# Moving the eight C chunks of a Mamba-2 mixer to the head of the weight stream, behind a small load of a core's own tokens

## The diff under test

The own tokens and the three before them (x_own) get a small load of their own, first in the queue. The first chunk of weights is a load by itself; the pack of constants follows it, and the 256 token window is loaded behind the third load of weights. The eight C chunks stand at the head of the order, each with its convolution, in place of the first six wide chunks; their results are kept in a buffer of eight. The groups lose their C chunk and have 12 to 14 wide chunks. dt's sum gets a tile of its own.

```diff
-FIRST_LIGHTS = 6
-LIGHTS = [13, 13, 13, 13, 12, 12, 11, 11]
+LIGHTS = [14, 14, 14, 13, 13, 12, 12, 12]
...
-    lights(FIRST_LIGHTS)
-    add("x_split")
+    for g in range(SSD_GROUPS):
+        add("tall", g, 1, chunk=True)
+        add("convolve", g, 1)
+        if g == SSD_GROUPS // 2 - 1:
+            add("x_split")
     add("dt_split")
...
     for g in range(SSD_GROUPS):
         for f in range(FEATS):
-            add("tall", g, f, chunk=True)
-
             following = {0: (g, 2), 1: None, FEATS - 1: (g + 1, 0)}.get(f, (g, f + 1))
+            if f != 1:
+                add("tall", g, f, chunk=True)
             if f and following and following[0] < SSD_GROUPS:
                 add("tall_split", *following)
-            add("convolve", g, f)
+            if f != 1:
+                add("convolve", g, f)
...
-    lone = set(range(total - len(LAST_COLS) - 1, total))
+    lone = {0} | set(range(total - len(LAST_COLS) - 1, total))
...
+        dt_proj = sbuf("dt_proj", SEQ)
...
-        c_act = sbuf("c_act", 2, OWN)
+        c_act = sbuf("c_act", SSD_GROUPS, OWN)
...
+        conv_index = {details: n for n, details in enumerate(s[3] for s in steps if s[0] == "convolve")}
...
-            sp_eng.dma_start(pack[:], a["pack"]).then_inc(consts_landed, 16)
-            sp_eng.dma_start(x_raw[:].rearrange("p n k t -> p (n k t)"), a["x_win"]).then_inc(x_landed, 16)
+            sp_eng.dma_start(x_own[:].rearrange("p k t -> p (k t)"), a["x_own"]).then_inc(x_own_ready, 16)
...
             for n in range(len(loads)):
                 if not by_pool(n):
                     begin_load(sp_eng, n)
+                if n == 0:
+                    sp_eng.dma_start(pack[:], a["pack"]).then_inc(consts_landed, 16)
+                if n == 2:
+                    sp_eng.dma_start(x_raw[:].rearrange("p n k t -> p (n k t)"), a["x_win"]).then_inc(x_landed, 16)
...
             def tall_chunk(c, g, f):
-                n = FEATS * g + f
-                if n < 2:
-                    pe.wait_ge(kv_taken, n + 1)
-                else:
+                n = conv_index[g, f]
+                if n == 0:
+                    pe.wait_ge(x_own_ready, 16)
+                elif n in (SSD_GROUPS, SSD_GROUPS + 1):
+                    pe.wait_ge(kv_taken, n - SSD_GROUPS + 1)
+                elif n > 1:
                     pe.wait_ge(proj_taken, n - 1)
...
                 elif kind == "kv":
+                    if details[0] == 0:
+                        pe.wait_ge(proj_taken, SSD_GROUPS)
...
-                    dve.wait_ge(low_copied, (FEATS - 1) * g + (f if f else 1))
+                    dve.wait_ge(low_copied, n - SSD_GROUPS + 1)
...
             dve.wait_ge(consts_landed, 16)
-            dve.wait_ge(x_landed, 16)
-            V.tensor_copy(x_own[:], x_raw[:].rearrange("p n k t -> p (n k) t")[:, :, SEQ - OWN - REACH:SEQ]).then_inc(x_own_ready, 1)
```

More of the change, by code:

```diff
@@ L561, in wide_chunk @@
                 last = k == WIDE_CHUNKS[w] - 1
-                if w == W_Q and k == 0:
-                    pe.wait_ge(x_own_ready, 1)
                 if k == 0 and w >= 2 and w not in (W_O, W_O + 1, W_DOWN, W_DOWN + 1):
@@ L662, in _ @@
                     for m in range(2):
-                        mm = pe.transpose(turn(t)[:, SSD_HEADS * m:SSD_HEADS * (m + 1)], proj[0:SSD_HEADS, P * m:P * (m + 1)],
+                        mm = pe.transpose(turn(t)[:, SSD_HEADS * m:SSD_HEADS * (m + 1)], dt_proj[0:SSD_HEADS, P * m:P * (m + 1)],
                                           ident[0:SSD_HEADS, 0:SSD_HEADS])
@@ L704, in _ @@
                     g = details[0]
-                    pe.wait_ge(conv_act, FEATS * g + 2)
+                    pe.wait_ge(conv_act, conv_index[g, 0] + 1)
                     begin_turn(t)
                     for m in range(2):
-                        mm = pe.matmul(turn(t)[:, OWN * m:OWN * m + OWN], b_act[:, g % 2, P * m:P * m + P], c_act[:, g % 2, :],
+                        mm = pe.matmul(turn(t)[:, OWN * m:OWN * m + OWN], b_act[:, g % 2, P * m:P * m + P], c_act[:, g, :],
                                        start=True, stop=True)
@@ L712, in _ @@
                     g, f = details
-                    pe.wait_ge(conv_act, FEATS * g + f + 3)
+                    pe.wait_ge(conv_act, conv_index[g, f + 2] + 1)
                     turn_tiles(t, [x_act[:, f % 2, P * m:P * m + P] for m in range(2)])
@@ L824, in _ @@
                     elif f == 1:
-                        dst = c_act[:, g % 2, :]
+                        dst = c_act[:, g, :]
                     else:
                         dst = x_act[:, f % 2, :]
-                    if f < 2 and g >= 2:
+                    if f == 0 and g >= 2:
                         act.wait_ge(y_done, g - 1)
@@ L956, in convolve @@
                 bias = feat[:, F_BIAS + n:F_BIAS + n + 1]
+                n = conv_index[g, f]
                 if n:
                     dve.wait_ge(conv_done, n)
-                else:
-                    wait_turn(dve, turn_of["dt_turn",])
                 if f == 1:
@@ L1040, in _ @@
                     dve.wait_ge(dt_low, 1)
-                    V.tensor_tensor(proj[0:SSD_HEADS], y_ps[0:SSD_HEADS, 0:SEQ], low[0:SSD_HEADS, 0, :], ALU.add
+                    V.tensor_tensor(dt_proj[0:SSD_HEADS], y_ps[0:SSD_HEADS, 0:SEQ], low[0:SSD_HEADS, 0, :], ALU.add
                                     ).then_inc(dt_summed, 1)
@@ L1284 @@
             "x_win": window.reshape(P, -1),
+            "x_own": np.ascontiguousarray(window[:, :, SEQ - OWN - REACH:]).reshape(P, -1),
             "pack": np.concatenate([constants(core), feat, np.repeat(sinks, OWN, axis=0)] + vectors + [keys], axis=1),
```

## The program it belongs to

```python
def token_mixer(x, ...):
    proj = x @ w_in
    z, xbc, dt, q, k, v, ga, gb = jnp.split(proj, IN_SPLITS, axis=-1)
    xbc = jax.nn.silu(causal_depthwise_conv(xbc, conv_w, conv_b))   # 4 taps
    xs, bm, cm = jnp.split(xbc, (SSD_D_INNER, SSD_D_INNER + SSD_GROUPS * SSD_STATE), axis=-1)
    dt = jax.nn.softplus(dt + dt_bias)
    y = ssd_chunked(xh, dt, a, bm, cm)          # 8 groups, C (cm) against B (bm)
    y = (y + d_skip[:, None] * xh) * silu(z)    # then RMS norm by group
    y_att = sliding_window_sink_attention(q, k, v, sinks)
    merged = sigmoid(ga) * (y_ssd @ w_pa) + sigmoid(gb) * (y_att @ w_pb)
    return merged @ w_o
# x = layer_norm(alpha * x + token_mixer(x)); x = layer_norm(alpha * x + swiglu(x))
```

## The kernel as it stood

| | |
|---|---|
| time, median of 3 runs | 990.82 us (990.61 to 995.1) |
| the profiled execution's own time | 989.49 us |
| its span (slowest core) | 987.8 us |
| TensorE matmul busy | 867.0 us (88%) |
| VectorE / ScalarE busy | 328.1 us (33%) / 233.3 us (24%) |
| moved by DMA | 354.57 MB, mean 359 GB/s |
| spans of the working cores 0, 2, 4, 6 | 977.7, 971.5, 979.2, 987.8 us |
| chain that ended last | PE 56%, DMA 37%, DVE 4% |

### Its profile

The page is one execution under the profiler, slowest core; times in us unless marked ns, Lnnn a source line. Parts: engine busy times, 40 slices in busy tenths (PEclk is TensorE's granted clock), DMA queues, the critical chain, the costliest instruction groups (busy, mean ns, idle before and its releaser), DMA issues.

```text
span 987.8 us, 10642 instructions; the slowest of 8 cores (6.8 to 987.8 us)
## 1 busy us (share of the span) xinstructions
PE 867.0 (88%) x4520; PEld 460.8 (47%) x4520; DVE 328.1 (33%) x524; ACT 233.3 (24%) x332; POOL 46.4 (5%) x97
## 2 busy tenths in 40 slices
PE   3898997999999999999889998969877777778876
PEld 1555665666666666666556653423222222332222
DVE  2345743736746466464465532010000000000001
ACT  2344422534434355342233320001000000000000
POOL 1000000000000000000000000000000000000000
PEclk9999999999999999999899998999999999998999
DMA  8999897688797888888687799999999999999995
GB/s 362 427 425 419 301 342 271 261 317 328 291 349 286 320 333 311 311 305 305 218 321 276 284 361 431 428 426 425 431 425 429 428 427 429 427 429 427 428 429 218
DMA packets 25183, 354.57 MB, mean 359 GB/s; under 512 B 2800, under 2 KB 2800, under 8 KB 3504
## 3 DMA queue, kind: packets, MB, share of 16 engines
q1 hardware_dynamic: 13392, 186.38, 46.4%
q0 software_dynamic: 11744, 167.52, 42.4%
HBM read 353.36 MB, written 0.52 MB: 358 GB/s over the span
## 4 chain that ended last, share of the span: by engine, by line
PE 56%; DMA 37%; DVE 4%; issue 1%; ACT 1%; SPq 0%; DVEq 0%
DMA ring_sb<-weights 37%; PE wide_ps L589 26%; PE tall_ps L626 14%; PE tall_ps L628 7%; PE tall_ps L646 2%; PE turn_ps L548 1%; PE y_ps L726 1%; DVE w_lo_sb L1086 1%; ACT w_hi_sb L803 1%; PE turn_ps L701 1%; PE tall_ps L673 1%; PE tall_ps L675 0%; PE tall_ps L674 0%; PE y_ps L626 0%; PE turn_ps L758 0%
## 5 line engine op out<-in xcount | busy, mean ns | idle before, releaser
L626 PE MATMUL tall_ps<-x_hl_sb,w_hi_sb 128*128 128x512 f32 x640 | 236.7, 411 | 15.4 <-DVE w_lo_sb L1086 15.4
L589 PE MATMUL wide_ps<-ring_sb,x_t_sb 128*64 128x512 f32 (+1 forms) x768 | 162.7, 569 | 43.9 <-DMA ring_sb<-weights 42.4
L1086 DVE TENSOR_TENSOR w_lo_sb<-ring_sb,w_hi_sb 128x1024 fp32r<-128x1024 f32 (+1 forms) x98 | 117.3, 1214 | 196.4 <-ACT w_hi_sb L803 196.0
L628 PE MATMUL tall_ps<-x_hl_sb,w_lo_sb 128*128 128x256 f32 x640 | 182.1, 285 | 0.0
L589 PE MATMUL wide_ps<-ring_sb,x_own_sb 128*64 128x512 f32 x640 | 148.0, 604 | 18.4 <-DMA ring_sb<-weights 18.4
L626 PEld LDWEIGHTS tall_ps<-x_hl_sb,w_hi_sb 128*128 128x128 f32 x640 | 123.1, 192 | 76.2 <-issue 46.7
L803 ACT ACTIVATE w_hi_sb<-ring_sb 128x1024 fp32r<-128x1024 f32 (+1 forms) x98 | 100.6, 1046 | 135.3 <-PE tall_ps L628 60.9
L628 PEld LDWEIGHTS tall_ps<-x_hl_sb,w_lo_sb 128*128 128x128 f32 x640 | 123.6, 193 | 0.0
L589 PEld LDWEIGHTS wide_ps<-ring_sb,x_t_sb 128*64 128x64 f32 x768 | 52.0, 138 | 150.9 <-DMA ring_sb<-weights 73.7
L589 PE MATMUL wide_ps<-ring_sb,hidden_t_sb 128*64 128x512 f32 (+2 forms) x368 | 83.6, 603 | 19.0 <-DMA ring_sb<-weights 18.8
L589 PEld LDWEIGHTS wide_ps<-ring_sb,x_own_sb 128*64 128x64 f32 x640 | 42.8, 138 | 98.8 <-issue 92.3
(11 more groups left out here) (165 smaller groups left out, 555.9 us busy)
## 6 DMA issues: line engine op xcount, KB each, us to landing
ring_sb<-weights SPq DMA_DIRECT2D x85, 2048.0 KB, 18.9
ring_sb<-weights POOLq DMA_DIRECT2D x79, 2048.0 KB, 16.4
x_raw_sb<-x_win SPq DMA_DIRECT2D x1, 2048.0 KB, 8.0
ln_par_sb<-ln_rows SPq DMA_DIRECT2D x1, 2048.0 KB, 17.7
ring_sb<-weights SPq DMA_DIRECT2D x1, 1600.0 KB, 24.3
ring_sb<-weights SPq DMA_DIRECT2D x1, 1024.0 KB, 19.4
ring_sb<-weights POOLq DMA_DIRECT2D x1, 1024.0 KB, 17.8
ring_sb<-weights POOLq DMA_DIRECT2D x1, 512.0 KB, 14.3
```

Source lines behind the costliest of these rows:

```text
L589: mm = pe.matmul(wide(w)[OWN * j:OWN * j + OWN, first:first + n], stationary(w, PER * k + i), weights[:, at:at + n], start=k == 0 and i == ...
L626: pe.matmul(bank, hi[:, cols], x.rearrange("p o t -> p (o t)"), start=m == 0 and k == 0, stop=False, skip_group_check=True)
L628: mm = pe.matmul(bank[:, 0:SEQ], lo[:, cols], x[:, 0, :], start=False, stop=m == 1 and k == KT // 2 - 1, skip_group_check=True)
L1086: V.tensor_tensor(lo_of(chunk_of[chunk])[:, cols], weights[:, cols], w_hi[:, m, 0:n].bitcast(F32), ALU.subtract).then_inc(lo_done, 1)
```

## On the chip

Run time went up by 2.5%.

The kernel became slower: 1019.11 us median (1012.23 to 1027.89, 4 runs) against 991.65 us (990.61 to 995.1); the ratio is 1.0248, 95% interval 1.0188 to 1.0307, so about 24.6 us. The forecast was 984 us, range 979 to 991. The profiled execution, 1027.89 us, was a disturbed one, which the ratio leaves out: cores 0 and 2 took longer than the other die, so rows are shown from core 6 (997.5 us, and 995.9 to 997.8 us in the other executions), and the sums, means of the four working cores of that same execution, 30.4 us above before, can be some us too large.

What follows compares the result with a forecast made beforehand. DMA was taken to bound the start until about 31 us, TensorE from there to the mixer's end near 590 us, then DMA. 990.8 less 8.8 gained (19.0 - 10.2) plus 2.5 given back made 984.5; predicted 984 us, range 979 to 991.

Steps and rivals of the forecast that it cites:

- A C chunk takes 3.72 us: Kernel start: a C chunk costs 3.72 us of TensorE, so eight cost 29.8 us against 10.7 for six wide chunks.
- Dt starts 10 us later: After the C chunks at the head: they end near 41 us, so dt starts 10 us later than at 31.
- No idle time to recover in the key/value stage: The 31 to 76 us stretch: TensorE is busy 43.24 of 45 us, so the later dt start cannot be recovered there.
- 19.0 us moved out of the mixer, 2 to 3 us given back: Mixer: 19.0 us of TensorE work moves ahead of dt; 2 to 3 us return as group 0's wait for weight halves.
- The way to a slower kernel that the forecast thought strongest: Mixer: every group needs C chunks as filler, all 19.0 us freed become waits, giving 1001 us; slower overall had chance 0.08.
- The 0.6 us of idle time in 170 us: Mid mixer: TensorE idles only 0.6 us in 170 with VectorE busy 98.71, cited against the slower case.

## Looking back

### Why the prediction was wrong

**The main cause is TensorE's clock in the eight C chunks.** They take 54.85 us in one stretch at the head, 6.86 us each, and took 3.72 us each between other products before. With each of their products run over twice the columns, and nothing else changed, the eight chunks ended at 42.2 us in place of 63.5, and the kernel took 994.99 us (ratio to before 1.0046, 1.0001 to 1.0091) where the change took 1019.11 us (1.0248, 1.0188 to 1.0307): some 20 of the 25 us lost. With products of a constant tile ahead of them, six chunks took 3.59 us each, until a wait of 1.31 us; the last two took 6.78 us each, at a granted clock of 0.50, which is the level of 1.2 GHz. The Trainium skill ("TensorE: Matmul & The Clock Gate", section "What's actually happening") says that "the default state is throttled, and activity releases the throttle". The traces agree in that the first products of every kernel here are slow (before the change the first wide products took 1.06 to 1.11 us, the median one 0.59). The same section ties the clock to how busy the engine has been; by the profile's busy column it was busy 50.00 of 50 us (10 to 60 us) in the changed kernel, and yet its products kept the length of the low level, 421 ns, so busy time as a profile counts it does not tell whether the clock rises, and the measurement decides.

**"A C chunk takes 3.72 us" is the step that failed.** The length was read from a stretch in which the chunk stood among wide chunks and split products, at a granted clock of 1.00, and carried over to a place with nothing ahead of it. The first product did start early, at 8.76 us (forecast 9.5). But the eight chunks took 54.85 us where about 31.5 with waits were assumed, 23.3 us too few.

**"Dt starts 10 us later" was wrong by 26 us** (67.1 against 31.0 us, so 36.1 later). Besides the clock, the sum had no term for the hand-over: in this kernel's order dt's weights are split only behind the last C chunk's convolution. The chain there is VectorE's copy at 63.7 us, four convolution steps, then the split by ScalarE and VectorE, and TensorE waits 3.45 us (1.79 us before dt in the old order). To the 23.3 us of the eight chunks come these 3.4 us, and against them stands 0.7 us of earlier start. Dt's own products, the first of them still slow, added 1.9 us on average, which the sum did not have either.

**"No idle time to recover in the key/value stage" was right but one-sided.** That stage can lose: it went from a mean of 38.2 to 47.8 us, though not on core 6 (38.3 and 37.6 us). It needs two chunks in 4.85 us, 2.1 MB, or 432 GB/s, and the slices of the profile's page at the full rate show 425 to 431. So it has nothing in hand when a load comes late, though the 1% between the two rates is itself worth only 0.4 us of it (an estimate from these figures). The waits have a shape of their own, shown here by DMA rates of core 2 of the changed kernel from 85 to 130 us, in 40 equal slices, and by the busy time of one flat stretch (PE, PEld, DVE, ACT, POOL, then granted clock, DMA share, GB/s):

```profile
GB/s 379 408 451 452 350 408 422 408 451 437 422 379 422 408 204 0 29 15 204 117 408 422 408 248 218 262 437 364 393 160 15 29 29 29 29 248 262 422 437 437
```

```profile
119.00:124.00 5.00, 3.99 (x16) 1.88 (x14) 0.24 (x1) 1.33 (x2) 0.53 (x1) 0.92 0.06 26
```

A share of 0.06 is one DMA engine in 16, and 26 to 29 GB/s is near a sixteenth of the full rate (427 / 16 = 26.7): it looks as if one of the 16 were finishing by itself, while ScalarE, which begins the split, waits for that load and TensorE then waits for the split. The Trainium skill ("DMA: Bandwidth & Descriptors", section "Queues, rings and completion order") says that every queue row has a ring of its own on each engine; the rows of this trace agree with that in so far as one engine's work goes on while the others have none, though they do not name the engine. With the loads alone changed the stage took 40.2 to 48.3 us while the kernel, at 993.9 us, could not be told from before (ratio 1.003, 0.9987 to 1.0074). Why one part lags on some cores and not on others stays open: giving the first load two chunks again left two cores at 42 us with the old order (993.2 us) and brought the wider products no time (994.89 us).

**"19.0 us moved out of the mixer, 2 to 3 us given back" held.** From the last key/value product to the end the cores took 16.9 us less on average, against 16.5 forecast: in the mixer TensorE was busy 18.9 us less and idle 2.6 us more. The wait in group 0 grew from 1.81 to 5.53 us on core 6. The way to a slower kernel that the forecast thought strongest, all groups waiting for the weight halves once their C chunk was gone, did not come: all waits for the halves in the mixer together went from 6.7 to 10.1 us, and most of that is group 0. The 0.6 us of idle time in 170 us, on which the forecast leaned, were core 6's in that stretch alone; over the whole mixer the four cores had idled 9.6 us on average before.

**With the clock mostly back, no gain was left either.** With the C products run over twice the columns the first key/value product came 15.7 us later than before (10.2 forecast), the key/value stage took 5.0 us more (0 forecast), and the rest 16.0 us less (16.5 forecast): +4.7 us, in line with the measured ratio of 1.0046. So the hand-over, a first chunk that was still slow (5.4 to 6.9 us) and the key/value waits are enough to undo the forecast of -6 us. No run here had the first chunk fast with nothing put ahead of it, so what the change would bring at the full clock throughout is not shown.

### What to carry to other kernels

A product's duration belongs to the clock of the stretch it was read in: before moving products over few columns to the very start of a kernel, ask what will have raised the clock there, and price them at both lengths. Work that fills idle time also has to hand over: look at what the other engines must finish before the next stage's first operand, and whether the stage behind can afford to start with DMA stopped.

### What the runs showed that was not expected

- The granted-clock column reads 1.00 from 10 to 60 us in the changed kernel although all its C products take 421 ns and their weight loads 333 ns. In the kernel with products of a constant tile ahead of them, C chunks of that same length (6.78 us for a chunk) stand at 0.50, and those of 3.59 us at 1.00. At the head of a trace the durations tell the clock, the column does not.
- C chunks with nothing between them kept the raised clock for 21.55 us but did not raise it in 54.85 us; a wait of 1.31 us was followed by its fall, within the next chunk or so.
- Products over 134 columns in place of 67 made the stretch of eight chunks 21 us shorter (42.2 us in place of 63.5 at its end).
